# Branch products of a decoder layer: f32 matmuls against three rounded passes on pairs of tiles

**Profiler page.** How to read it: one execution, slowest core, us unless ns; L and a number is a source line. 1 busy time by engine, 2 the same in 40 slices (tenths; PEclk the granted TensorE clock), 3 DMA queues, 4 the chain that set the end, 5 groups by cost and what they waited for, 6 DMA issues and landing times. The chain is left out here.

```text
span 1793.0 us, 29773 instructions
## 1 busy us (share of the span) xinstructions
PE 1695.0 (95%) x11010; PEld 1467.3 (82%) x11010; DVE 810.3 (45%) x1865; ACT 733.4 (41%) x1107; POOL 718.5 (40%) x458
## 2 busy tenths in 40 slices
PE   4999999999999989999979989999999999999997
PEld 2887889887668869998867879898866678899996
DVE  2464276656431353332255534865753323533323
ACT  2455634333534244442344554442354332444422
POOL 1444556646113433333333445655551234433331
PEclk8999999999999989999999999999999999999999
DMA  8365335437675344445624553352576744444440
GB/s 355 112 250 188 106 113 176 136 107 271 224 280 183 118 181 149 150 159 199 212 104 186 198 192 88 126 199 84 171 261 241 274 144 167 142 141 153 153 142 30
DMA packets 73521, 307.67 MB, mean 172 GB/s; under 512 B 15842, under 2 KB 25506, under 8 KB 43426
## 3 DMA queue, kind: packets, MB, share of 16 engines
q1 hardware_dynamic: 73378, 305.77, 48.8%
HBM read 291.81 MB, written 13.94 MB: 171 GB/s over the span
## 5 line engine op out<-in xcount | busy, mean ns | idle before, releaser
L2151 POOL TENSOR_TENSOR wlx<-ring,wh 128x1024 fp32r<-128x1024 f32 x172 | 409.6, 2381 | 635.9 <-ACT wh L1171 628.3
L454 PE MATMUL zps<-uhi,wh 128*128 128x320 f32 x1232 | 382.9, 323 | 2.3 <-DVE qabs L1635 1.7
L455 PE MATMUL zps<-ulo,wh 128*128 128x320 f32 x1232 | 368.8, 312 | 0.0
L1171 ACT ACTIVATE wh<-ring 128x1024 fp32r<-128x1024 f32 x172 | 182.2, 1060 | 356.4 <-PE zps L455 220.1
L2272 POOL TENSOR_TENSOR wlo<-ring,whi 128x1024 fp32r<-128x1024 f32 x66 | 160.3, 2429 | 307.7 <-ACT whi L1134 307.2
L454 PEld LDWEIGHTS zps<-uhi,wh 128*128 128x128 f32 x1232 | 235.3, 191 | 16.0 <-issue 7.7
L455 PEld LDWEIGHTS zps<-ulo,wh 128*128 128x128 f32 x1232 | 235.5, 191 | 0.9
L938 PE MATMUL zps<-xhi,whi 128*128 128x320 f32 x688 | 212.8, 309 | 0.0
L940 PE MATMUL zps<-xhi,wlo 128*128 128x320 f32 x688 | 212.6, 309 | 0.0
L939 PE MATMUL zps<-xlo,whi 128*128 128x320 f32 x688 | 212.6, 309 | 0.0
L459 PE MATMUL zps<-uhi,wlx 128*128 128x320 f32 x1232 | 206.2, 309 | 0.0
(11 more groups left out here) (288 smaller groups left out, 2520.3 us busy)
## 6 DMA issues: line engine op xcount, KB each, us to landing
ring<-wpack_dram SPq DMA_DIRECT2D x222, 1024.0 KB, 4.9
arena<-cache_dram SPq DMA_DIRECT2D x128, 320.0 KB, 4.8
arena<-stateA_dram SPq DMA_DIRECT2D x2, 2064.0 KB, 9.6
o_cn_s<-arena SPq DMA_DIRECT2D x2, 2064.0 KB, 11.8
arena<-stateD_dram SPq DMA_DIRECT2D x2, 2048.0 KB, 11.7
o_ret_s<-arena SPq DMA_DIRECT2D x2, 2048.0 KB, 11.0
x<-x_dram SPq DMA_DIRECT2D x2, 1280.0 KB, 9.6
o_y<-x SPq DMA_DIRECT2D x4, 640.0 KB, 3.0
```

Source lines behind the costliest of these rows:

```text
L454: nc.tensor.matmul(o, hi[:, k * P:(k + 1) * P], xh[:, k, :], start=k == 0, stop=False)
L455: last = nc.tensor.matmul(o, hi[:, k * P:(k + 1) * P], xl[:, k, :], start=False, stop=False)
L1171: nc.scalar.activation(wh[:, i, :], ring[:, g % RING, i * 1024:(i + 1) * 1024], ACT.Copy).then_inc(*ev("act_hq", (q, i), layer=layer))
L2151: G().tensor_tensor(low_ring(SPLIT[q])[:, half], ring_of(SPLIT[q])[:, half], wh[:, i, :], ALU.subtract).then_inc(*ev("pool_l", (q, i)))
```

**Starting point.**

| | before |
|---|---|
| median time of 3 runs | 1792.98 us (1792.64 to 1793.83) |
| time of the profiled execution | 1794.95 us, span 1793.0 us |
| TensorE matmul busy | 1695.0 us, 95% of the span |
| VectorE busy | 810.3 us, 45% |
| ScalarE busy | 733.4 us, 41% |
| GpSimd busy | 718.5 us, 40% |
| DMA | 307.67 MB, mean 172 GB/s |

**Reference program.**

```python
def mixer_branches(u, pos, lw, st, mla_past):
    z = u @ lw['w_in'] + lw['b_in']
    ...
    y_c, buf1 = conv_module(c_glu, buf0, lw['conv_w'], lw['conv_b'], lw['conv_ln_g'], lw['conv_ln_b'])
    ...
    ys = jnp.stack([y_a, y_b, y_c, y_d], axis=2)
    proj = jnp.einsum('btnw,nwd->btnd', ys, lw['w_branch'])
    g = jax.nn.sigmoid(gates.reshape(B, T, N_BRANCH, D_MODEL))
    out = jnp.sum(g * proj, axis=2) @ lw['w_out']
```

**Modification.** The blocks of branches 2 and 1 join the split blocks: ScalarE rounds their weights, GpSimd takes the rest. `y` is split as well: ScalarE copies it to a rounded tile `yhi`, VectorE subtracts to get `ylo`. For branch 2 the copy follows each of the four SiLUs, and VectorE's four subtractions stand ahead of the sample work of the next slots; for branch 1 the prompt columns are split in slots 6 and 7 and the sample columns after the last slot. TensorE takes the tiles of a block two at a time into two PSUM buffers: for each chunk both tiles by `yhi`, then both by `ylo`, then the low weights of the first and of the second tile. The middle and the end of a slot come after the first and the second pair.

```diff
@@ -80,7 +80,7 @@
 BLOCKS += [("out", i) for i in range(4)] + FFN[:1] + [("ada", a) for a in range(20, 24)] + FFN[1:]
 NBLK = len(BLOCKS)
 
-SPLIT = [b for b in BLOCKS if b[0] in ("in", "out")]
+SPLIT = [b for b in BLOCKS if b[0] in ("in", "out") or b[0] == "branch" and b[1] in GATE_ORDER[2:]]
 RING = 3
 
 
@@ -336,6 +336,7 @@
         uhi, ulo = over("uhi", [P, KC, T], "u"), over("ulo", [P, KC, T], "x")
 
         wlx = over("wlx", [P, RING, 2048], "ring")
+        yhi, ylo = over("yhi", [P, 4, T], "arena", ARENA - 32 - 4 * T), over("ylo", [P, 4, 4, T], "y")
         ghi, glo = over("ghi", [P, KC, T], "arena"), over("glo", [P, KC, T], "arena", KC * T)
         hhi, hlo = over("hhi", [P, FT, T], "arena"), over("hlo", [P, FT, T], "arena", FT * T)
 
@@ -743,10 +744,10 @@
                         in_tiles((f"g{n}_{i}", f"g{n}_{i + 1}"), [("act_gt", (n, i)), ("act_gt", (n, i + 1))], fill=fill or (None, None))
 
                     def branch(n, half, fill=None):
+                        if ("branch", n, half) in SPLIT:
+                            return split_branch(n, half, fill)
                         k, w = weights(("branch", n, half))
-                        pe.wait_ge(*at(*{0: ("dve_ay", 2), 2: ("act_cy", 3), 3: ("dve_dy", 2), 1: ("act_s", "ys")}[n]))
-                        if n == 1:
-                            pe.wait_ge(*at("act_pa", ("yb", BH - 1)))
+                        pe.wait_ge(*at(*{0: ("dve_ay", 2), 3: ("dve_dy", 2)}[n]))
                         for i in range(4):
                             group("z", ("br", n, half + i), ("dve_br", (n, half + i)),
                                   [(w[:, (i * 4 + c) * P:(i * 4 + c + 1) * P], y[:, n, c, :]) for c in range(4)])
@@ -754,6 +755,34 @@
                                 last_use(k, "pe_z", ("br", n, half + 3))
                             if fill:
                                 fill(i)
+
+                    def split_branch(n, half, fill):
+
+                        q = SPLIT.index(("branch", n, half))
+                        k, _ = weights(("branch", n, half))
+                        for j in range(2):
+                            pair = [half + 2 * j, half + 2 * j + 1]
+                            ps = [bank("z", ("br", n, d), ("dve_br", (n, d))) for d in pair]
+                            pe.wait_ge(*at("act_hq", (q, j)))
+                            for c in range(4):
+                                pe.wait_ge(*at("act_yh", (n, c)))
+                                for i in range(2):
+                                    nc.tensor.matmul(ps[i][:, 0:T], wh[:, j, (4 * i + c) * P:(4 * i + c + 1) * P], yhi[:, c, :], start=c == 0, stop=False)
+                            for c in range(4):
+                                pe.wait_ge(*at("dve_yl", (n, c)))
+                                for i in range(2):
+                                    last = nc.tensor.matmul(ps[i][:, 0:T], wh[:, j, (4 * i + c) * P:(4 * i + c + 1) * P], ylo[:, n, c, :], start=False, stop=False)
+                            last.then_inc(*ev("pe_h", (q, j)))
+                            pe.wait_ge(*at("pool_l", (q, j)))
+                            for i in range(2):
+                                for c in range(4):
+                                    last = nc.tensor.matmul(ps[i][:, 0:T], wlx[:, k % RING, (8 * j + 4 * i + c) * P:(8 * j + 4 * i + c + 1) * P], yhi[:, c, :],
+                                                            start=False, stop=c == 3)
+                                last.then_inc(*ev("pe_z", ("br", n, pair[i])))
+                            if j == 1:
+                                last_use(k, "pe_z", ("br", n, pair[1]))
+                            if fill:
+                                fill(2 * j + 1)
 
                     def slot(b, middle, end):
 
@@ -1403,6 +1432,8 @@
                         for j in range(4):
                             act.wait_ge(*at("dve_c", ("xn", j)))
                             go("act_cy", j, y[:, 2, j, :], y[:, 2, j, :], ACT.Silu, bias=sw("clb", j), scale=sw("clg", j))
+                            act.wait_ge(*at("act_cy", j))
+                            go("act_yh", (2, j), yhi[:, j, :], y[:, 2, j, :], ACT.Copy)
 
                     def sample_exp(b):
                         r = b % 2
@@ -1441,29 +1472,34 @@
                                 n, i = which
                                 gates(n, i, 1, follow=False)
                                 in_the_middle(b)
-                                if (n, i) != (2, 6):
-                                    after(f"g{n}_{i}", 0)
+                                after(f"g{n}_{i}", 0)
                                 gates(n, i + 1, 1, follow=False)
-                                if (n, i) != (2, 6):
-                                    after(f"g{n}_{i + 1}", 1)
+                                after(f"g{n}_{i + 1}", 1)
                             elif kind == "branch":
                                 in_the_middle(b)
-                                if which == [2, 4]:
-                                    high(SPLIT.index(("in", "g1_0", "g1_1")))
+                                high(SPLIT.index(("branch", *which)) + 1)
                             else:
                                 ada(which[0], which[0] + 1)
                         if b == CONV_NORM:
                             conv_silu()
+                        if b == 6:
+                            act.wait_ge(*at("pe_z", ("br", 2, 7)))
+                            go("act_yh", (1, "prompt"), yhi[:, :, 0:SEQ], y[:, 1, :, 0:SEQ], ACT.Copy)
                     go("act_s", "ys", y[:, 1, :, SAMP], m("ys")[:, 0:4 * NS].rearrange("p (j t) -> p j t", j=4), ACT.Copy)
-                    gates(1, 6, 2, follow=False)
-
-
-                    high(SPLIT.index(("out", 0)))
+                    act.wait_ge(*at("act_s", "ys"))
+                    for c in range(4):
+                        go("act_yh", (1, c), yhi[:, c, SAMP], y[:, 1, c, SAMP], ACT.Copy)
+                    gates(1, 6, 2)
+                    high(SPLIT.index(("branch", 1, 4)))
+
+
                     for k in range(KC):
                         act.wait_ge(*at("dve_br", (1, k)))
                         if k == 0:
                             act.wait_ge(*at("pe_m", ("so", NB - 1)))
                         go("act_go", k, ghi[:, k, :], gsum[:, k, :], ACT.Copy)
+                        if k in (3, 5):
+                            high(SPLIT.index(("out", 0)), (k // 2 - 1,))
                     for i in range(1, 4):
                         high(SPLIT.index(("out", i)))
 
@@ -2036,12 +2072,21 @@
                         sample_turned(b)
                         if b == CONV_NORM:
                             conv_scale()
+                            for j in range(4):
+                                dve.wait_ge(*at("act_yh", (2, j)))
+                                V().tensor_tensor(ylo[:, 2, j, :], y[:, 2, j, :], yhi[:, j, :], ALU.subtract).then_inc(*ev("dve_yl", (2, j)))
+                        if b == 7:
+                            dve.wait_ge(*at("act_yh", (1, "prompt")))
+                            V().tensor_tensor(ylo[:, 1, :, 0:SEQ], y[:, 1, :, 0:SEQ], yhi[:, :, 0:SEQ], ALU.subtract).then_inc(*ev("dve_yl", (1, "prompt")))
                         for kind, *which in SLOTS[b]:
                             if kind == "branch":
                                 gated(*which)
                             elif kind == "ada" and which[0] % 2 == 0:
                                 ada(which[0] - 2, which[0])
                         sample_scaled(b)
+                    for c in range(4):
+                        dve.wait_ge(*at("act_yh", (1, c)))
+                        V().tensor_tensor(ylo[:, 1, c, SAMP], y[:, 1, c, SAMP], yhi[:, c, SAMP], ALU.subtract).then_inc(*ev("dve_yl", (1, c)))
                     gated(1, 0)
                     gated(1, 4)
 
@@ -2254,7 +2299,7 @@
                             conv_taps(9 + 5 * i, 14 + 5 * i)
                     conv_taps(24, CW)
                     low_of("g2_2")
-                    for q in range(SPLIT.index(("in", "g2_4", "g2_5")), len(SPLIT)):
+                    for q in range(SPLIT.index(("branch", 2, 0)), len(SPLIT)):
                         low(q)
 
                     pool.wait_ge(*at("act_w", (0, 0)))
```

**Effect.** Run time went up by 0.67%.

| | before | after |
|---|---|---|
| median time | 1794.78 us (6 runs) | 1804.85 us (6 runs, 1804.18 to 1810.96) |
| ratio | | 1.0067, 95% interval 1.0048 to 1.0087 |
| profiled execution | 1794.95 us, span 1793.0 us | 1804.31 us, span 1802.5 us |

The account below looks back on a forecast made before the run. TensorE, 95% busy, was taken to set the end; 14 us saved by rate against buffer waits, tail and slot 2's delay gave about +3 us a layer, +6 in all: 1798.5 us, 8 in 10 between 1789 and 1804.

Parts of the forecast that it names:

- The rate: Branches 2 and 1: 24 rounded matmuls take 3.5 us where two f32 tiles took 4.4; 14 us removed over the kernel.
- The wait for PSUM buffers: Next pair waits for VectorE's gating: three waits of 0.9 us in branch 1; branch 2's second pair starts 1.8 us later.
- The late sample chain: Slot 2: copies between SiLUs and VectorE's subtractions delay the next batch's maximum and exponential; the slot's middle ends 3.7 us later.
- the sum: Whole kernel: savings and added waits together give about +3 us a layer, allowing for slack, +6 us in all.
- the allowance for slack: Slot 2's block ends 3 to 4.5 us later, yet about +3 us a layer was counted, allowing for slack.
- The tail: End of branch 1: two tiles to gate in place of one, 0.5 us added.
- The saving in branch 1: Branch 1 was to take near 17 us against 17.4, waits and tail included, called no gain.
- The other side of the forecast: Copies run faster than estimated and the sample chain has slack: most of 14 us stays, 1785 us; faster given 0.18.

**Why the prediction was right in direction and too small in size.**

The prediction was 1798.5 us (1789 to 1804), slower by about 6 us. Measured was a median of 1804.85 us, slower by 10 us between the medians and by 12 us in the ratio, 1.0067.

The main cause: the first block of branch 2, which stands in slot 2 right behind the four SiLUs, costs 5.9 us in the first layer and 4.2 us in the second, 10 of the 11.9 us found in the trace, while the three other rounded blocks of a layer (branch 2's second in slot 5, and the two of branch 1) give nothing. In the first layer's slot 2 the transposes in its middle come late (3.4 us), the second pair waits for a PSUM buffer (1.75 us), and TensorE's clock falls, so that the second pair takes longer than the f32 half did (0.7 us). With that one block put back to f32, and the splitting of y behind it, the slot took 17.49 and 19.17 us as before and the kernel stood at 1.0011 (0.9991 to 1.0032).

1. **The rate.** It was said that the three rounded passes take 3.5 us a pair of tiles in place of 4.4, 14 us less over the kernel. Right: with one tile at a time the two blocks of branch 1 took 14.02 us in place of 16.98.

2. **The wait for PSUM buffers.** It was said that a pair takes two of three buffers, so that the next pair waits for VectorE: 0.9 us three times in branch 1, 1.8 us in the middle of a block of branch 2. Right: 0.71, 0.82 and 0.70 us, and 1.68 us. Branch 1 took 17.0 us against 16.98 and slot 5 17.7 against 17.55; the gain of these blocks went wholly into the waits. The Trainium skill, page Perfetto Trace Analysis, section Optimization Strategy, says that a gap that repeats on the engine to be saturated can mean too little SBUF or PSUM for the next tile; the trace agrees, with the same 1.68 us in slots 2 and 5.

3. **The late sample chain.** It was said that four copies between the SiLUs, and VectorE's subtractions ahead of the next batch's maximum, make the slot's middle 3.7 us later. Right: 3.4 us in the first layer. With 38 further matmuls put into slot 2's waits, so that the clock stayed up, the exponential still held the transposes until 13.27 us into the slot (13.26 in the changed kernel), and moving the subtractions behind the maximum then took 1.6 us off the slot (21.8 to 20.2). What was not said is a second path that is nearly as late: in the changed kernel the first pair itself ended 2.8 us later than before (12.31 us into the slot, 9.53 before), because it waits for the copies and its last 16 matmuls ran at the lower clock (2.13 us from start to start for eight, 1.17 us at the full clock). There the exponential held the transposes for only 0.56 us more.

4. **What failed: the clock was not in the sum.** The second pair was priced at 3.5 us and took 5.2. TensorE got its first pair in drips with idles of 0.69, 0.75 and 0.40 us, and the granted clock fell to 0.50, 1.2 GHz; it came up and fell again in the 1.68 us wait. With the 38 matmuls in the waits it stayed at 1.00 and the slot was 1.55 us shorter in each layer (21.80 for 23.35). Against the kernel before it cost 1.6 us, and that in the first layer alone: in the second, the kernel before had lost 1.7 us in the same slot to a fall of its own. The Trainium skill, page TensorE: Matmul & The Clock Gate, section What's actually happening, gives the two levels, 1.2 and 2.4 GHz, and says that recent activity of TensorE sets which one holds. The trace agrees: eight matmuls took 2.34 us at 0.50 and 1.34 us at 1.00.

5. **What failed as well, and weighs most: the allowance for slack.** From a block that ends "3 to 4.5 us later" the sum went on with 3 us a layer. No slack showed: slots 3, 4 and 7 are the same to 0.01 us before and after. With the 3.4 us and 1.75 us as measured, less the 0.9 us that the second pair should have gained, a layer comes to 4.3 us; so the allowance took 2.5 us off the two layers, where the clock accounts for 1.6 and the tail for 1.6. TensorE is the bounding engine there, and a delay of it is carried to the end.

6. **The tail.** Gating two tiles in place of one behind the last block was put at 0.5 us and set against 0.4 us saved in branch 1. The stretch into the output grew by 0.8 and 0.7 us, and branch 1 saved nothing: 1.6 us in all, where the sum had 0.1 us a layer. Of the growth 0.4 us a layer is the gating, as was said (VectorE begins the eight subtractions of the gated sum 2.10 us behind the projection's first matmul, 1.70 before), and 0.3 us is the first of these subtractions, which took 0.82 us in place of 0.49. The saving in branch 1 was a misreading: 17.4 us is the length of the row, which counts the last matmul to its end; from start to start the blocks took 16.98 us before.

The other side of the forecast, that most of the 14 us stays, did not come about, even where the pairs were taken away: with one tile at a time the kernel was at 1.0026 (1.0009 to 1.0042). The 5.9 us saved in branch 1 and 3.2 in slot 5 met the 3.5 lost in slot 2, 6.3 us in slot 6, where the transposes came so early that they waited 1.71 us for the exponential and the clock fell to 0.66, and 2.7 us behind branch 1, where VectorE's first subtraction of the gated sum took 2.05 us in place of 0.49. That these waits come from VectorE is read from the trace, not tried by a run of its own.

**What to carry to other kernels.**

Before two tiles are made side by side, count the output buffers: with three, each pair waits until the consumer has freed the pair before, and the wait (here 0.7 to 1.7 us) can be the whole gain of a faster product. When an operand has to be split first, look at what stands behind the splitting in program order on each engine; here four subtractions of 0.5 us held a reduction, an exponential and the transposes behind it, at 1.6 us a slot once the clock stayed up. A forecast of a bounding engine needs its waits twice, once as time and once as the chance that the clock falls in them, and no discount for slack unless a row shows the slack.

**What the runs showed of the hardware that was not expected.**

The same idle does not always cost the same clock. In the kernel before, 1.63 us without matmuls left the granted clock at 1.00 in the first layer and took it to 0.70 in the second, where the 16 matmuls behind it took 6.24 us in place of 4.55. Idles of under 0.8 us each, with two matmuls between them, took it to 0.50. With matmuls put into the waits of slot 2 it fell in slot 5, behind a wait of 1.84 us (17.7 to 19.4 us); with VectorE's subtractions moved as well, the same wait of 1.84 us in slot 5 left it at 1.00 (17.85 us). What decides between the two is open.

A VectorE step on 64 x 1 elements that mostly takes 0.15 us took 2.36 us in slot 6 of the kernel with one tile at a time; it ended at 531.57, when a GpSimd subtraction ended at 531.56. In slot 2 of the kernel before it took 2.12 us and ended at 465.92, the GpSimd subtraction beside it at 465.91. The two rows of slot 6, VectorE and GpSimd:

```profile
529.21 2.36 DVE L2052 TENSOR_TENSOR stats<-stats 64x1 f32<-64x1 f32 x1
```

```profile
526.69 4.87 POOL L2195 TENSOR_TENSOR wlx<-ring,wh 128x1024 fp32r<-128x1024 f32 x2 [9.93 <-ACT wh L1199]
```

That GpSimd held VectorE is inferred from the two ends alone; no run took the one away.
